# Head mixing: a new order at the turn of a pair, buffers by parity, and smaller steps inside

**Trace summary.** How to read it: one execution, slowest core, us unless ns; L and a number is a source line. 1 busy time by engine, 2 the same in 40 slices (tenths; PEclk the granted TensorE clock), 3 DMA queues, 4 the chain that set the end, 5 groups by cost and what they waited for, 6 DMA issues and landing times. The chain is left out here.

```text
span 3782.2 us, 47277 instructions
## 1 busy us (share of the span) xinstructions
PE 3340.8 (88%) x16928; PEld 2736.5 (72%) x16928; DVE 1981.4 (52%) x2832; ACT 1575.5 (42%) x2072; POOL 348.3 (9%) x294
## 2 busy tenths in 40 slices
PE   6999999995799888998869998839999999999980
PEld 4888888883578777776758786838888888888860
DVE  4001100012566666666532322248888888888865
ACT  4111111111234433444331211337777777777761
POOL 0000000000000101001000000131212211111112
PEclk9999999997689888989879999569999999999995
DMA  3112211112111111110124322439999999999966
GB/s 140 67 67 75 75 67 67 67 72 83 43 33 42 42 50 48 39 41 21 37 103 164 126 101 68 156 133 376 372 383 376 372 380 377 379 387 378 384 252 279
DMA packets 211965, 635.56 MB, mean 168 GB/s; under 512 B 109924, under 2 KB 115300, under 8 KB 148516
## 3 DMA queue, kind: packets, MB, share of 16 engines
q1 hardware_dynamic: 202148, 600.91, 43.8%
q0 software_dynamic: 9728, 33.60, 2.2%
HBM read 586.23 MB, written 81.76 MB: 177 GB/s over the span
## 5 line engine op out<-in xcount | busy, mean ns | idle before, releaser
L1963 DVE TENSOR_TENSOR w_lo_e<-raw,w_hi_e 128x2048 fp32r<-128x2048 f32 x384 | 874.0, 2290 | 178.9 <-ACT w_hi_e L1902 178.9
L1902 ACT ACTIVATE w_hi_e<-raw 128x2048 fp32r<-128x2048 f32 x384 | 735.8, 1927 | 297.6 <-PE ps_y L2019 110.0
L234 PE MATMUL psA<-hn_hi,w_hi 128*128 128x512 f32 x1184 | 473.2, 400 | 6.5 <-DVE w_lo L218 6.5
L236 PE MATMUL psA<-hn_hi,w_lo 128*128 128x512 f32 x1184 | 467.0, 394 | 0.0
L235 PE MATMUL psA<-hn_lo,w_hi 128*128 128x512 f32 x1184 | 464.6, 392 | 0.0
L218 DVE TENSOR_TENSOR w_lo<-wraw,w_hi 128x2048 fp32r<-128x2048 f32 x37 | 84.8, 2293 | 710.1 <-ACT w_hi L193 710.1
L200 ACT ACTIVATE z_sb<-psA 128x512 f32<-128x512 f32 x74 | 44.2, 598 | 720.9 <-PE psA L236 720.9
L234 PEld LDWEIGHTS psA<-hn_hi,w_hi 128*128 128x128 f32 x1184 | 222.6, 188 | 57.9 <-DVE w_lo L218 6.7
L236 PEld LDWEIGHTS psA<-hn_hi,w_lo 128*128 128x128 f32 x1184 | 222.5, 188 | 57.9
L235 PEld LDWEIGHTS psA<-hn_lo,w_hi 128*128 128x128 f32 x1184 | 222.7, 188 | 53.2
L1514 PE MATMUL psD<-wo_hi,y_hi 128*128 128x512 f32 x512 | 201.2, 393 | 40.5 <-DVE wo_lo L1486 40.5
(11 more groups left out here) (310 smaller groups left out, 5828.2 us busy)
## 6 DMA issues: line engine op xcount, KB each, us to landing
raw<-in_w_gate SPq DMA_DIRECT2D x128, 1024.0 KB, 9.5
raw<-in_w_up SPq DMA_DIRECT2D x128, 1024.0 KB, 7.2
raw<-in_w_down SPq DMA_DIRECT2D x128, 1024.0 KB, 8.9
wraw<-in_w_in SPq DMA_DIRECT2D x37, 1024.0 KB, 5.3
wo_raw<-in_w_out SPq DMA_DIRECT2D x32, 1024.0 KB, 5.2
zT<-z_sb SPq DMA_DIRECT2D x36, 512.0 KB, 3.0
y<-yk SPq DMA_DIRECT2D x8, 2048.0 KB, 15.4
z<-zT SPq DMA_DIRECT2D x26, 512.0 KB, 4.8
```

Source lines behind the costliest of these rows:

```text
L234: nc.tensor.matmul(ps[2 * b + h][:, :], w_hi[:, b, k, :], hn_hi[:, k, cols], start=k == 0, stop=False)
L236: last = nc.tensor.matmul(ps[2 * b + h][:, :], w_lo[:, b, k, :], hn_hi[:, k, cols], start=False, stop=k == KT - 1)
L1902: nc.scalar.activation(hi[:, s, :], raw[:, r, :], ACT.Copy).then_inc(hi_set, 1)
L1963: nc.vector.tensor_tensor(lo[:, s, :], raw[:, r, :], hi[:, s, :].bitcast(F32), ALU.subtract).then_inc(lo_set, 1)
```

**Old kernel.**

| what | value |
|---|---|
| kernel, median of 3 runs | 3756.73 us (3754.04 to 3771.05) |
| the profiled execution | 3783.97 us, span 3782.2 us |
| TensorE busy | 3340.8 us (88%) |
| VectorE busy | 1981.4 us (52%) |
| ScalarE busy | 1575.5 us (42%) |
| chunks of the first pair begin | 1053.9 us |
| chunks of the last pair begin | 1902.0 us |
| from one pair's chunks to the next, mean of seven | (1902.0 - 1053.9) / 7 = 121.2 us |

**Computes.**

```python
def step(state, inp):                      # RWKV-7, state is (value dim, key dim)
    r_t, w_t, k_t, v_t, a_t, b_t = inp
    sa = jnp.einsum('bhvk,bhk->bhv', state, a_t)
    state = (state * w_t[:, :, None, :] + sa[..., None] * b_t[:, :, None, :]
             + v_t[..., None] * k_t[:, :, None, :])
    return state, jnp.einsum('bhvk,bhk->bhv', state, r_t)
...
kk = kk / jnp.maximum(jnp.sqrt(jnp.sum(kk * kk, axis=-1, keepdims=True)), 1e-12)
k = k * (1.0 + (a - 1.0) * k_a.astype(f32))
y = _wkv7_scan(rh, heads(decay), kh, vh, -kk, kk * heads(a))
y = ((y - mu) * lax.rsqrt(var + RWKV_GN_EPS)).reshape(bsz, t, c)
bonus = jnp.sum(rh * kh * r_k.astype(f32), axis=-1, keepdims=True) * vh
out = (y + bonus.reshape(bsz, t, c)) * g
...
s = s - slopes[:, :, None, None] * dist    # attention
p = jax.nn.softmax(jnp.concatenate([s, sink], axis=-1), axis=-1)[..., :-1]
```

**Change tried.**

- At the turn TensorE does two LoRA products of the next pair and the bonus before any transposition of outputs. The outputs are transposed three chunks later instead of two, so three are left for the next turn, and the other engines follow this order.
- The next pair's receptance and keys lie in buffers by parity; the scaled rows are taken from them, and the copy `AR` and the function `row_operands` are gone. The products with the keys are two of 128 columns instead of one of 256. The parameters and the shifted keys of a pair are made at the end of the turn two before.
- The sink is a 193rd score column. Scores are negated, so that the minimum is the bias of the exponential.
- The state: the identity product is gone; ScalarE makes a decayed copy `Sd`, and VectorE adds it to the decayed product, in two 64x64 blocks.
- The last doubling level (64) takes 64x64 quarters for its transpositions, its two products and its copies.
- The turns are written out in full instead of a loop.

```diff
-        def run(engine, body):
-            body(0, first=True)
-            with engine.Fori(1, PAIRS - 1) as turn:
-                body(turn)
-            body(PAIRS - 1, last=True)
+        def run(body):
+            for turn in range(PAIRS):
+                body(turn, first=turn == 0, last=turn == PAIRS - 1)
...
# TensorE, beginning of a turn
-                    if not first:
-                        flip_out(turn - 1, TT - 2)
                     if not last:
-                        lora(n, 0, first)
+                        lora(n, 0)
                         lora(n, 1)
                     bonus(turn, first)
+                    if not first:
+                        flip_out(turn - 1, TT - 3)
                     attend(attend_pe, pe, turn, "gap 0")
+                    if not first:
+                        flip_out(turn - 1, TT - 2)
                     if not last:
                         lora(n, 2)
                         lora(n, 3)
+                        sums(n)
                     if not first:
                         flip_out(turn - 1, TT - 1)
-                    if not last:
-                        sums(n)
                     attend(attend_pe, pe, turn, "gap 1")
...
                         chunk(turn, j, last)
-                        if j >= 2:
-                            flip_out(turn, j - 2)
+                        if j >= LAG:                    # LAG = 3
+                            flip_out(turn, j - LAG)
...
# VectorE, beginning of a turn
-                    if not last:
-                        parameters(n)
-                    if not first:
+                    if first:
+                        parameters(1)
+                        shift_in(1, 1, 0)
+                    else:
                         normalise(turn - 1, TT - 2)
                         stats(turn - 1, TT - 1)
+                    bonus(turn, 0)
+                    bonus(turn, 1)
                     if not last:
-                        shift_in(n, 1, 0)
                         keys(n)
                         shift_in(n, 0, 1)
...
# the state
-                        mm(ps_S, ident[:, :], Ss[:, j % 2, :], start=True, stop=False)
-                        mm(ps_S, nat[:, j, 1, :], nat[:, j, 2, :], start=False, stop=False)
+                        mm(ps_S, nat[:, j, 1, :], nat[:, j, 2, :], start=True, stop=False)
...
-                            nc.vector.scalar_tensor_tensor(Ss[:, (j + 1) % 2, :], ps_S, dec[:, j:j + 1], ones[:, :], ALU.mult, ALU.mult)\
-                                .then_inc(s_set.sem, 1)
+                            wait(dve, sd_set, turn, j + 1)
+                            for h in range(2):
+                                ins = nc.vector.scalar_tensor_tensor(Ss[hs(h), (j + 1) % 2, hs(h)], ps_S[hs(h), hs(h)], dec[hs(h), j:j + 1],
+                                                                     Sd[hs(h), hs(h)], ALU.mult, ALU.add)
+                            ins.then_inc(s_set.sem, 1)
...
+                            wait(act, s_set, turn, j + 1)
+                            nc.scalar.activation(Sd[:, :], Ss[:, j % 2, :], ACT.Copy, scale=dec[:, j:j + 1]).then_inc(sd_set.sem, 1)
...
# the last level (TOP = 6, low and high are the halves of 128)
+                    for i in range(8 if lev == TOP else 0):
+                        u = 8 * g + i
+                        ins = mm(ps[T_BANK[g]][low, i * HEAD:(i + 1) * HEAD], SC[high, u, 0, low], Y[high, u, high], start=True, stop=True)
...
+                    for i in range(8 if lev == TOP else 0):
+                        ins = mm(ps[Y_BANK[g]][low, i * HEAD:(i + 1) * HEAD], X[low, 8 * g + i, low],
+                                 T1[low, lev - BASE, g, i * HEAD:(i + 1) * HEAD], start=True, stop=True)
...
+                def flip_top(turn, g):
+                    wait(pe, y_set, turn, through(TOP - 1, g + 1))
+                    for i in range(8):
+                        ins = nc.tensor.transpose(ps[Y_BANK[g]][low, i * HEAD:(i + 1) * HEAD], Y[low, 8 * g + i, low], ident[low, low])
+                    ins.then_inc(x_done.sem, 1)
...
# attention, ScalarE
-                    nc.scalar.activation(es[:, j % 4, h:h + 1], sink_now[:, h:h + 1], ACT.Exp, bias=nmx[:, c, h:h + 1])
-                    ins = nc.scalar.activation(E[:, c, h, :], S[:, c, h, :], ACT.Exp, bias=nmx[:, c, h:h + 1],
+                    ins = nc.scalar.activation(E[:, c, h, :], S[:, c, h, :], ACT.Exp, bias=least[:, c, h:h + 1], scale=-1.0,
                                                accum_out=rs[:, j % 4, h:h + 1])
```

More of the change, by code:

```diff
@@ L454, in attend_act @@
                 c = j % 2
-                wait(act, neg_set, turn, j + 1)
+                wait(act, least_set, turn, j + 1)
                 if j >= 2:
@@ L637, in _ @@
                 return_blocks(0)
[L638 to L642, removed]
+                for turn in range(PAIRS):
+                    body(turn, first=turn == 0, ahead=turn < PAIRS - 2, last=turn == PAIRS - 1)
                 store_y(PAIRS - 1)
@@ L672, in _ @@
                 norm(0)
-                run(pool, body)
+                run(body)
                 spread(PAIRS - 1, TT - 1)
@@ L693, in _, with scale_k, scale_r @@
                 act.wait_ge(v_set, TT)
-                def scale_kr(turn, first=False):
+                def scale_k(turn):
                     wait(act, z_loaded, turn, 48)
                     wait(act, par_set, turn, 1)
-                    if not first:
-                        wait(act, ar_set, turn - 1, TT)
-                    for i in (1, 0):
-                        nc.scalar.activation(mix[:, i, :], z3[:, i, 1:], ACT.Copy, scale=par[:, OMU_R + i:OMU_R + i + 1]).then_inc(scaled.sem, 1)
+                    nc.scalar.activation(shifted(turn, 1), z3[:, 1, 1:], ACT.Copy, scale=par[:, OMU_K:OMU_K + 1]).then_inc(scaled.sem, 1)
+                def scale_r(turn):
+                    if turn >= 2:
+                        wait(act, ar_used, turn - 2, TT)
+                    nc.scalar.activation(shifted(turn, 0), z3[:, 0, 1:], ACT.Copy, scale=par[:, OMU_R:OMU_R + 1]).then_inc(scaled.sem, 1)
                 def scale_v(turn, first=False):
@@ L759, in body @@
                         tanh(turn + 1, 1)
-                        square(turn + 1)
+                    decay(turn, first)
                     if not first:
-                        shift(turn - 1, TT - 1)
+                        shift(turn - 1, TT - 2)
+                    attend(attend_act, act, turn, "gap 0")
                     if not last:
@@ L770, in body @@
                     for lev in range(BASE, LEVELS):
-                        for g in range(GROUPS):
+                        for g in range(PACKS if lev == TOP else 0):
+                            wait(act, x_done, turn, 2 * GROUPS + g + 1)
+                            nc.scalar.activation(X[low, 8 * g:8 * g + 8, low], ps[Y_BANK[g]][low, :].rearrange("p (u c) -> p u c", c=HEAD), ACT.Copy)\
+                                .then_inc(x_set.sem, 1)
+                        for g in range(GROUPS if lev < TOP else 0):
                             wait(act, x_done, turn, (lev - BASE) * GROUPS + g + 1)
@@ L793, in body @@
                             copy_nat(turn + 1, j)
-                        if j >= 2:
-                            shift(turn, j - 2)
+                        if j >= LAG:
+                            shift(turn, j - LAG)
                         attend(attend_act, act, turn, f"chunk {j}")
-                scale_kr(0, first=True)
+                        if j == TT - 2 and turn + 2 < PAIRS:
+                            scale_k(turn + 2)
+                scale_k(0)
+                square(0)
+                scale_r(0)
                 tanh(0, 0, first=True)
                 tanh(0, 1)
-                square(0)
                 tanh(0, 2)
@@ L807, in _ @@
                     copy_nat(0, j)
-                run(act, body)
-                for j in (TT - 2, TT - 1):
+                run(body)
+                for j in range(TT - LAG, TT):
                     shift(PAIRS - 1, j)
@@ L876, in _ @@
                 for b in range(2):
-                    for lev in range(BASE, LEVELS):
+                    for lev in range(BASE, TOP):
                         for u in range(8):
@@ L930, in unit_keys @@
                 def unit_keys(turn):
+                    wait(dve, kk_raw, turn, 1)
                     for i in range(2):
                         wait(dve, norm_wide, turn, i + 1)
-                        nc.vector.tensor_tensor(kk[:, half(i)], kk[:, half(i)], ps[WIDE_BANK[i]][:, :], ALU.mult).then_inc(kk_set.sem, 1)
+                        o = k_buf[:, turn % 2, half(i)]
+                        nc.vector.tensor_tensor(o, o, ps[WIDE_BANK[i]][:, :], ALU.mult).then_inc(kk_set.sem, 1)
                 def log_decay(turn, first=False):
@@ L1041, in body @@
                         normalise(turn - 1, TT - 1)
-                    bonus(turn, 0)
-                    if first:
```

(63 more changed lines are left out.)

175 lines of the change are left out of this document (98 added, 77 removed).

**Effect.** New time over old: 0.9563, so faster.

| | before | after |
|---|---|---|
| kernel, median | 3755.39 us (3753.02 to 3771.05) | 3604.9 us (3580.07 to 3612.96) |
| ratio, 95% interval | | 0.9563 (0.9532 to 0.9594) |
| the profiled execution | 3783.97 us, span 3782.2 us | 3599.5 us, span 3597.7 us |
| TensorE busy | 3340.8 us (88%) | 3218.1 us (89%) |
| VectorE busy | 1981.4 us (52%) | 1950.0 us (54%) |

The kernel became 150 us faster by the medians. The two profiled executions differ by more, 184.5 us. Of that, 155 us lie in head mixing: seven turns of 121.2 us took 848.1 us, seven of 99.0 us take 692.9 us. The time ahead of the first pair's chunks is nearly the same (1053.9 and 1052.0 us). Another 8 us lie between the beginning of the last pair's chunks and the first product of the projection that follows (1987.5 - 1902.0 = 85.5 us before, 1822.5 - 1744.9 = 77.6 us after).

What follows compares the result with a forecast made beforehand. TensorE was taken to bound head mixing; 7 us of waits, 4.5 us of work and 5.5 us of clock made 17 us a turn, 119 us over seven turns, giving 3638 us, range 3575 to 3700.

Steps and rivals of the forecast that it cites:

- TensorE bounds the kernel here: Head mixing: TensorE bounds a steady turn, busy 109.75 of 121.00 us, against 77.11 for VectorE and 47.34 for ScalarE.
- the waits, 7 us a turn: TensorE's waits in head mixing: 8 us at the turn and a third of 3 us small ones go, 2 us return.
- work, 4.5 us a turn: TensorE in head mixing: dropping the state's identity product saves about 2 us, the last level's 64x64 product groups 2.5 us.
- the clock, 5.5 us a turn: Last chunks and turn: fewer gaps keep TensorE's granted clock up for half of the low stretch, 5.5 us.
- The way to the other side: State's update behind ScalarE's copy ends last per chunk, clock stays down: 6 us lost per turn, 3800 us; slower, chance 0.03.

**Why the prediction was right, and which of its terms were not.**

The forecast was 3638 us in a range of 3575 to 3700; the kernel took 3604.9 us, 150 us less than before. The forecast gain was 117 us.

**The main cause.** TensorE bounds head mixing, and it no longer waits for outputs that VectorE has just normalised. Of the 21.1 us that a turn lost (121.9 to 100.7 us, means of six), 8.8 us are TensorE's idle time (11.9 to 3.1 us). The other 12.4 us are busy time, of which about 6 us are work and, by difference, about 6 us the clock. The most important single part is the lag: with the outputs transposed two chunks later instead of three, and nothing else undone, the kernel takes 3692.4 us, 87 of the 150 us. In that kernel TensorE is idle 7.1 us a turn, and its same 777 operations are busy 104.9 us instead of 97.6, so the waits cost more through the clock than by themselves. The order at the turn comes second: with two transpositions put ahead of the LoRA products and the bonus the kernel takes 3650.0 us, 45 us more. One of its profiled turns lost 20 us to the clock alone, without a wait in front of the fall, so part of these 45 us may be chance; the other turns make it about 41 us. With those two in their old form (the transposition of chunk 6 leading the turn), the last level whole and the attention's products alternating, it takes 3736.4 us, 131 us more than the kernel after.

**Step: TensorE bounds the kernel here.** Right. A turn of the kernel after is 100.7 us with TensorE busy 97.6, and with the last level whole again, 4.05 us more of its work by the rows, a turn at the same mean clock of 0.98 was 3.3 us longer (99.86 against 96.56 us).

**Step: the waits, 7 us a turn** (8 us at the turn and a third of 3 us in the chunks gone, 2 us come back). The sum was near (8.8 us), its parts were not. The two waits of the turn, 5.97 and 1.76 us, did go. But of the 3 us of waits ahead of the transpositions inside the chunks the forecast took a third as gone; they went entirely, and the forecast had put the lag beside the order as a small thing. It is the larger one. In the chunk VectorE updates the state (0.58 us, once TensorE has made the product) and only then normalises (0.54 us); with a lag of two TensorE asks for that chunk's output at that very moment and waits in each of five chunks, 0.77 to 1.28 us in the turn looked at and 3.0 us in the fifth of them where the full clock held until there; with a lag of three it never waits for it. That VectorE no longer stands at a loop's end was named as one reason; the kernel before with its turns written out took 3750.9 us against 3756.4, a ratio of 0.9987 (0.9973 to 1.0001). It took 2.8 us off the wait at the turn, but at the same mean clock of 0.90 a turn became only 1.3 us shorter (119.39 against 120.67 us).

**Step: work, 4.5 us a turn, with 2 us for the identity product of the state.** That term is next to nothing. The identity product stood in front of a wait for ScalarE's copy: at the full clock the product with that copy starts 0.53 us after the first of its group with the identity and 0.53 us without it; at the lower clock, 0.96 and 0.57 us, which concerns one chunk of a turn. The saving was read from busy time (3.4 us), which counts an operation done while the engine would have waited in any case. The last level's two product groups were put at 2.5 us; their rows fell by 3.2 us, and those of its transpositions, which the forecast left out, by 0.8 us. A turn gained 3.3 of these 4.05 us. The Trainium skill, TensorE: Matmul & The Clock Gate, section LDWEIGHTS (loading the stationary operand), has the time of a weight load follow its columns and not its rows; worked out from its formula, as an estimate, that is 107 ns for 128 columns and 53 ns for 64. The trace fits that in the spacing: 3.79 us for 32 records of one product group with 128 columns is 118 ns apart, 2.08 us with 64 columns is 65 ns. It fits in the rows too: in a turn of the kernel after, loads of 64 rows and 128 columns last 186 ns, of 128 and 128 192 ns, of 64 and 64 134 ns; these recorded lengths differ by less than the spacing does. One term was not seen at all: the attention's products now run two with 128 rows and then two with 64 rows instead of alternating, 1.08 us instead of 1.35 us in a chunk, 2.2 us in eight chunks. With the alternation and the identity put back the kernel took 3617.8 us, 13 us more. The difference is 1.6 us a turn, 2.2 us for the alternation less 0.6 us for a shorter wait, and nothing for the identity. So the work is about 6 us, but not the work that was named; that the term came out near 4.5 us is in part luck.

**Step: the clock, 5.5 us a turn,** by fewer gaps. About right: what is left of the busy time is about 6 us. That fewer waits keep the clock up shows in the runs on the mean. With a lag of two the granted clock of the kernel is 0.909 to 0.916 in four executions, with three 0.926 to 0.936, and the same 777 operations are busy 104.9 us a turn instead of 97.6. In three of six turns with a lag of two, four waits of 0.85 to 1.28 us are followed by 0.50, which is the 1.2 GHz of the two levels, to the end of the chunks. But the waits do not settle it turn by turn: in two other turns with the same waits the clock held through the fourth and only dipped to about 0.8 behind the fifth, and in one turn of the kernel with two transpositions moved it fell to 0.50 for 50 us with TensorE busy throughout. The Trainium skill, TensorE: Matmul & The Clock Gate, section What's actually happening, says that the throttled state is the default and that activity releases it. The trace agrees in part: the kernel with more waits has the lower clock on the mean, but the 50 us at 0.50 with a busy TensorE do not fit.

**The way to the other side**, that the state's update in two operations behind ScalarE's copy would end last in every chunk, did occur, in one step of a turn: ahead of chunk 7 TensorE waits 1.26 us for it, and 0.66 us with the old update. There VectorE's part of the blocks' inversion and a copy of parameters stand ahead of the update, without a gap between them. In the other chunks no such wait shows. Of the whole new state update nothing was gained that the runs show.

**What stays open.** With the four parts undone the kernel is still 20 us faster than before. The written-out turns give 5.5 us of that by the runs, and between nothing and 10 us by their interval; how the rest divides over the buffers by parity, the sink column and VectorE's places was not tried. In the run with two transpositions first at the turn the wait, 4.62 us, is ended by ScalarE, where the old one was ended by VectorE: it shows the price of a wait at that place, not the old wait itself. What takes the clock down without a wait stays open too.

**What to carry to other kernels.**

Where one engine bounds a pipeline and others hand results back to it, look at how far behind it asks for them: one more step of lag took away waits of about a microsecond each, and the clock that went with them was worth more than they (7.3 us against 4.0 us in a turn). Before counting an operation's busy time as a gain, look at the next row on that engine: if that one waits for another engine in any case, the operation was free or nearly so. And compare waits and turns only at the same clock: one wait was 0.23 us in some turns of the kernel before and 2.7 us in others, without any change.

**What the runs showed of the hardware that was not expected.**

- The granted clock fell behind waits that were each short, but not each time. With a lag of two TensorE was busy 3.92 us of 5.00 in the stretch ahead of the fall, at 1.00, and the clock was 0.50 ten microseconds later; in another turn of the same run a stretch with 3.63 us of 5.00 was followed by 1.00 again. In the kernel after, a wait of 1.26 us ahead of chunk 7 was followed by 0.78 and 0.50 in the next four microseconds in one turn, and by 1.00 for the next twelve in the turn with a mean clock of 0.98, where the wait was 1.26 us as well. The turns of the same program so take 96.6 to 102.5 us.
- Four small fp32 products took 1.35 us when 128-row and 64-row weights alternated and 1.08 us when each kind stood together, with the same operands (the marks of the accumulations moved along).
- One turn with 6.7 us of idle time and the usual 777 operations took 129 us at a mean clock of 0.74, its neighbours 106 and 108 us. Its clock was 0.50 from about 1160 to 1209 us while TensorE was busy without a gap, and had fallen behind some 40 us without one. The clock differs from turn to turn more than the work does, and single turns are compared only at the same clock.
